# Expert gathers on GpSimd without the limit of eight in flight

## The chip, the cores and the metric

The kernel runs on the 8 cores of one Trainium2 chip, each with its own share of the tokens; the cores don't exchange data. The metric is the device time of the slowest core in microseconds, as the median of several runs. The engines are called PE or TensorE (matrix products), DVE or VectorE, ACT or ScalarE, POOL or GpSimd, and SP or SyncE; POOL, SP and ACT issue transfers (DMAs), which 16 DMA engines of the core carry out.

## The reference

One decoder layer over 512 tokens of width 1024 in float32: a gated short convolution and a differential attention side by side, merged and normalized to `x1`, and then a channel mixer that looks up single-neuron experts. The change touches only the mixer:

```python
q = (x1 @ w_pq) in 8 heads x 2 halves
s = q . sub_keys                                  # 128 keys for each half
s1, i1 = top_k(s[first half], 16); s2, i2 = top_k(s[second half], 16)
top_s, top_i = top_k(s1[:, None] + s2[None, :], 16)
e_idx = i1[top_i // 16] * 128 + i2[top_i % 16]    # 16 of 16384 experts for each token and head
g = softmax(top_s)
act = gelu(u_tab[e_idx] . x1)
y = sum over heads and k of (g * act) * v_tab[e_idx]
out = layernorm(alpha * x1 + y)
```

`u_tab` and `v_tab` hold 16384 rows of 1024 float32 each, so a row has 4,096 bytes.

## The kernel before

Each core owns 64 tokens. With two heads side by side they fill the 128 partitions, and the 8 heads make 4 "folds" (`FOLDS`). The first half of the time (class `Mixers`) streams the weights in panels of 128 x 1024 through a ring in SBUF of `SLOTS` = 24 rows, each a tile of 128 x 1024; SP issues these loads. The class `Peer` then uses the same 24 slots for the expert rows. For each fold, table (u first, then v) and place k of 16 there is one gather: an indirect DMA that brings each partition the table's row that the pick of this partition names, 128 rows of 4,096 bytes. That is 4 x 2 x 16 = 128 gathers, in the order that `self.order` lists: fold 0's 16 u, fold 0's 16 v, fold 1's 16 u, and so on. Gather n goes to slot (PANELS + n) mod 24 and adds 16 to a semaphore of its slot when it has landed.

Five places matter for the change:

- `Peer.pool` (lines 1014 to 1034) issues the gathers on POOL, one after the other; POOL has no other work from then on. Before an issue it waits for up to three things. The slot: for the first 24 gathers that the last panel in the slot has been used (lines 1017 to 1022), afterwards that the row of gather n - 24 has been used, by VectorE for a u row (`dotted`) or by TensorE for a v row (`added`, line 1025). The limit: from gather 8 on, that gather n - 8 has landed (lines 1026 to 1029). The picks: at the start of each group of eight u rows, that VectorE has picked that group's experts (line 1031).
- `pick` and `pick_fold` (from line 1160) find the 16 experts of each token and head of one fold on VectorE.
- `weigh_fold` (from line 1211) multiplies each landed u row with `x1` on VectorE and sums the products (line 1216, 16 times in a fold), and then makes the fold's weights and, at line 1227, a tile `diagonal` with which TensorE sums rows. It needs ScalarE's gelu of the 16 sums in between (line 1143).
- `Peer.tensor` (lines 1089 to 1102) takes the v rows of the fold as they land, eight matrix products for each, once that fold's `diagonal` is ready; `row` (line 977) makes VectorE and TensorE wait for the landing.
- VectorE's order is written out: picks of folds 0 and 1, then weights of fold 0, picks of fold 2, weights of fold 1, picks of fold 3, weights of folds 2 and 3 (lines 1230 to 1236). After TensorE's last sum a normalization and the store of 256 KB end the kernel (lines 1238 to 1245, 1008).

Of the kernel before, what the change touches and what calls it, by code (L numbers as in the profile page):

```python
# [55 lines left out]
N_KEYS = 128  # L56
TOPK = 16
GROUP = 8
IN_FLIGHT = 8


SLOTS = 24
# [228 lines left out]
class Mixers:  # L291
# [99 lines left out]
    def pool(self, pool):  # L391

        ring, a = self.shared.ring, self.a

        pool.dma_start(self.freq[:], a["freq"]).then_inc(self.tables_loaded, 16)
        pool.dma_start(self.freq_row[:], a["freq_row"].broadcast_to([P, HALF_ROT])).then_inc(self.tables_loaded, 16)
        pool.dma_start(self.own_position[:, 0:1].bitcast(I32), a["own_position"]).then_inc(self.tables_loaded, 16)
        for head in range(HEADS):
            pool.wait_ge(self.wk_hi_taken, head + 1)
            self.nc.gpsimd.tensor_tensor(self.wk_lo[:, head % 2], ring.panel(pool, FIRST[f"k{head}"]),  # L400
                                         self.wk_hi[:, head % 2].bitcast(F32), ALU.subtract).then_inc(self.wk_lo_taken, 1)
            if head == 3:
                pool.dma_start(self.shared.choose[:], a["choose"]).then_inc(self.gate_rows_loaded, 16)
                pool.dma_start(self.gate_rows[:], a["gate_b"].rearrange("o (r n) -> (o r) n", n=HALF)) \
                    .then_inc(self.gate_rows_loaded, 16)
        for n in range(TT):
            pool.wait_ge(self.rows_hi_taken, n + 1)
            self.nc.gpsimd.tensor_tensor(self.rows_lo[:, n], ring.panel(pool, FIRST["x_rows"] + n),  # L408
                                         self.rows_hi[:, n].bitcast(F32), ALU.subtract).then_inc(self.rows_lo_taken, 1)
# [535 lines left out]
class Peer:  # L945
# [68 lines left out]
    def pool(self, pool):  # L1014
        for n, (fold, table, k) in enumerate(self.order):

            if n < SLOTS:
                last_panel = PANELS - SLOTS + n
                if last_panel < FIRST["pq01"]:
                    pool.wait_ge(self.shared.ring.used, last_panel + 1)  # L1020
                else:
                    pool.wait_ge(self.pq_done, 2 if last_panel < FIRST["pq23"] else 4)
            else:
                before_fold, before_table, before_k = self.order[n - SLOTS]
                pool.wait_ge((self.dotted, self.added)[before_table], TOPK * before_fold + before_k + 1)
            if n >= IN_FLIGHT:

                landed = n - IN_FLIGHT
                pool.wait_ge(self.gathered[landed % SLOTS], 16 * (landed // SLOTS) + 16)
            if table == 0 and k % GROUP == 0:  # L1030
                pool.wait_ge(self.picked, (TOPK * fold + k) // GROUP + 1)
            self.nc.gpsimd.indirect_dma_start(  # L1032
                self.shared.ring.rows[:, self.slot(n)], None, self.a[("u_tab", "v_tab")[table]][0],
                bass.IndirectOffsetOnAxis(ap=self.expert[:, fold, k:k + 1], axis=0)).then_inc(self.gathered[n % SLOTS], 16)
# [343 lines left out]
```

## Time and profile before

| what | value |
| --- | --- |
| median of 3 runs (422.43 to 427.56) | 422.53 us |
| the profiled execution, its own time | 423.26 us |
| its span, first to last instruction, slowest core (core 4) | 421.4 us |
| spans of the cores 0 to 7 | 416.5, 410.6, 418.9, 412.5, 421.4, 419.0, 414.7, 420.6 us |
| TensorE's granted clock, mean of the cores | 0.826 to 0.856 of full speed |
| busy: PE, DVE, ACT, POOL | 67%, 50%, 15%, 41% of the span |
| bytes moved by this core's DMA engines | 128.57 MB, of which the gathers' queue 67.14 MB |
| first gather issued, last gather issued (core 4) | 200.9 us, 403.8 us |

The page and the views are of core 4 unless a row says otherwise, and times in them count from the span's start. A line such as `L1032` is a line of the kernel before. "Idle before" is the time in which an engine did nothing ahead of an instruction, with what ended it; an instruction is put down to the engine, while waits on semaphores pass in the engine's sequencer, which may be some instructions ahead of it.

### The profile page before, as it was taken

The page shows a single profiled execution, that of the slowest core. Times are in us where ns is not written, and L with a number is a line of the kernel's source. Part 1 is how long each engine was busy: PE and PEld are TensorE (multiplying, and loading weights), DVE is VectorE, ACT ScalarE, POOL GpSimd, SP SyncE. Part 2 cuts the span into 40 slices and gives each one's busy share as a digit, 9 for nine tenths or more (in the row PEclk, how much of TensorE's full clock was granted, in tenths as well). Part 3 has the DMA queues.
Part 4 walks back from the last instruction along what each step waited for, and adds up shares of the span by engine and source line. Part 5 has one row for each costly group of instructions (what it writes and reads, how often), then busy time and mean ns, then how long its engine had stood idle before and what let it go on. Part 6 is the DMA issues. An engine that isn't in the chain of part 4 may idle for free.

```text
span 421.4 us, 5104 instructions; the slowest of 8 cores (410.6 to 421.4 us)
## 1 busy us (share of the span) xinstructions
PE 283.9 (67%) x1998; PEld 173.9 (41%) x1998; DVE 208.8 (50%) x480; ACT 64.8 (15%) x108; POOL 172.1 (41%) x149
## 2 busy tenths in 40 slices
PE   5999999799999999998940666105840066500863
PEld 4587555597636885556510423002410032200431
DVE  1798967545210112233899910789327730089103
ACT  3433043312211112012150110001100000000100
POOL 3335131180000000000778764777667665476720
PEclk9599999989999999989965598655995559955698
DMA  6999999959899968995699999999999999999991
GB/s 172 318 333 341 323 340 343 340 201 343 267 335 334 348 248 310 324 339 240 213 310 328 297 308 334 336 324 362 308 338 317 322 309 333 320 302 341 315 341 49
DMA packets 29154, 128.57 MB, mean 305 GB/s; under 512 B 4025, under 2 KB 4669, under 8 KB 22218
## 3 DMA queue, kind: packets, MB, share of 16 engines
q0 software_dynamic: 18592, 67.14, 48.8%
q1 hardware_dynamic: 10240, 60.90, 42.6%
q8 instruction: 16, 0.26, 0.3%
q10 hardware_dynamic: 298, 0.20, 0.1%
q14 instruction: 8, 0.07, 0.1%
HBM read 127.96 MB, written 0.26 MB: 304 GB/s over the span
## 4 chain that ended last, share of the span: by engine, by line
PE 43%; DMA 39%; issue 10%; POOL 5%; DVE 2%; ACT 0%; POOLq 0%; DVEq 0%
DMA ring<-in_u_tab,expert 19%; DMA ring<-in_v_tab,expert 18%; PE proj L184 13%; PE proj L451 9%; PE scores L555 5%; POOL ring L1032 5%; PE proj L478 4%; PE scores L451 3%; PE turn L488 2%; DMA ring<-in_panels 2%; PE scores L503 2%; PE proj L572 2%; PE turn L281 1%; PE scores L465 1%; POOL wk_lo L400 1%
## 5 line engine op out<-in xcount | busy, mean ns | idle before, releaser
L1097 PE MATMUL scores<-ring,diagonal 128*64 128x256 f32 x512 | 78.9, 455 | 119.1 <-DVE diagonal L1227 96.0
L1032 POOL DMA_INDIRECT ring<-in_u_tab,expert x64 | 68.2, 1065 | 143.7 <-DVE expert L1201 107.8
L1216 DVE SCALAR_TENSOR_TENSOR ring<-ring,x_both 128x1024 f32<-128x1024 f32 x64 | 77.1, 1223 | 73.4 <-DMA ring<-in_u_tab,expert 72.7
L1097 PEld LDWEIGHTS scores<-ring,diagonal 128*64 128x64 f32 x512 | 39.5, 161 | 159.6 <-DVE diagonal L1227 79.5
L1032 POOL DMA_INDIRECT ring<-in_v_tab,expert x64 | 70.2, 1096 | 29.6 <-issue 19.5
L400 POOL TENSOR_TENSOR wk_lo<-ring,wk_hi 128x1024 fp32r<-128x1024 f32 x8 | 20.1, 2506 | 39.9 <-ACT wk_hi L632 39.8
L184 PE MATMUL proj<-ring,own 128*64 128x512 f32 x128 | 29.9, 621 | 0.0
L1143 ACT ACTIVATE weight<-dots 128x16 f32<-128x16 f32 x4 | 0.9, 215 | 143.7 <-DVE ring L1216 143.7
L478 PE MATMUL proj<-ring,own 128*64 128x128 f32 x256 | 16.2, 288 | 3.1 <-issue 3.1
L408 POOL TENSOR_TENSOR rows_lo<-ring,rows_hi 128x1024 fp32r<-128x1024 f32 x4 | 10.4, 2632 | 18.4 <-ACT rows_hi L658 18.4
L478 PEld LDWEIGHTS proj<-ring,own 128*64 128x64 f32 x256 | 15.4, 147 | 4.2 <-issue 4.2
L184 PEld LDWEIGHTS proj<-ring,own 128*64 128x64 f32 x128 | 9.3, 143 | 18.6 <-issue 18.6
L451 PE MATMUL proj<-x_hi,wk_hi 128*128 128x512 f32 x48 | 13.9, 423 | 3.0 <-ACT x_hi L665 3.0
L184 PE MATMUL proj<-ring,x1T 128*64 128x256 f32 x128 | 14.4, 381 | 0.5 <-issue 0.5
L451 PE MATMUL proj<-x_hi,wk_lo 128*128 128x512 f32 x48 | 13.9, 425 | 0.5 <-POOL wk_lo L400 0.5
L451 PE MATMUL proj<-x_lo,wk_hi 128*128 128x512 f32 x48 | 13.8, 422 | 0.0
L451 PEld LDWEIGHTS proj<-x_hi,wk_hi 128*128 128x128 f32 x48 | 9.3, 202 | 7.4 <-issue 5.6
L1242 DVE SCALAR_TENSOR_TENSOR x<-x,scores 128x256 f32<-128x256 f32 x2 | 0.8, 421 | 23.1 <-PE scores L1097 23.1
L792 DVE TENSOR_TENSOR kT<-kT,k_partner 128x512 f32<-128x512 f32 x8 | 11.8, 1479 | 0.3
L184 PEld LDWEIGHTS proj<-ring,x1T 128*64 128x64 f32 x128 | 9.4, 137 | 4.7 <-issue 0.9
L632 ACT ACTIVATE wk_hi<-ring 128x1024 fp32r<-128x1024 f32 x8 | 8.5, 1058 | 17.1 <-PE proj L451 9.2
L898 DVE TENSOR_TENSOR conv<-zT,conv_w 128x512 f32<-128x512 f32 x2 | 1.4, 692 | 19.6 <-ACT zT L716 19.6
(224 smaller groups left out, 401.0 us busy)
## 6 DMA issues: line engine op xcount, KB each, us to landing
ring<-in_panels SPq DMA_DIRECT2D x53, 1024.0 KB, 17.4
ring<-in_panels SPq DMA_DIRECT2D x6, 512.0 KB, 10.3
sub_keys<-in_sub_keys_columns SPq DMA_DIRECT2D x1, 1024.0 KB, 5.7
ring<-in_u_tab,expert POOLq DMA_INDIRECT x64, 11.6
ring<-in_v_tab,expert POOLq DMA_INDIRECT x64, 11.0
own<-in_own_columns SPq DMA_DIRECT2D x1, 256.0 KB, 16.3
mask<-in_mask SPq DMA_DIRECT2D x1, 256.0 KB, 26.2
x<-in_own_rows SPq DMA_DIRECT2D x1, 256.0 KB, 17.4
```

Of the source, the lines that this page charges most:

```text
L184: last = self.nc.tensor.matmul(out[OWN * half:OWN * half + OWN], left(c), panel[:, HALF * half + columns.start:HALF * half + columns.stop] ...
L400: self.nc.gpsimd.tensor_tensor(self.wk_lo[:, head % 2], ring.panel(pool, FIRST[f"k{head}"]), self.wk_hi[:, head % 2].bitcast(F32), ALU.sub ...
L408: self.nc.gpsimd.tensor_tensor(self.rows_lo[:, n], ring.panel(pool, FIRST["x_rows"] + n), self.rows_hi[:, n].bitcast(F32), ALU.subtract).t ...
L451: last = nc.tensor.matmul(out, by[:, P * c:P * c + P], x[:, c], start=(at == 0), stop=(at == len(order) - 1))
L478: nc.tensor.matmul(out[OWN * parity:OWN * parity + OWN, at], self.own[:, k], panel[:, P * k:P * k + P], start=(k == 0), stop=(k == DT - 1))
L488: last = nc.tensor.matmul(halo[TILE * tile:TILE * tile + TILE, at], self.halo_tile[:, k], panel[:, P * k:P * k + P], start=(k == 0), stop= ...
L555: last = nc.tensor.matmul(scores[:, c % 4], rows[:, tile, P * c:P * c + P], probs[:, tile], start=(n == 0), stop=(n == len(passes) - 1))
L632: nc.scalar.activation(self.wk_hi[:, head % 2], panel, ACT.Copy).then_inc(self.wk_hi_taken, 1)
L792: v_.tensor_tensor(self.kT[:, slot], self.kT[:, slot], self.k_partner[:], ALU.add).then_inc(self.k_ready, 1)
L1032: self.nc.gpsimd.indirect_dma_start(self.shared.ring.rows[:, self.slot(n)], None, self.a[("u_tab", "v_tab")[table]][0], bass.IndirectOffse ...
L1097: last = nc.tensor.matmul(self.sums[part][OWN * half:OWN * half + OWN], self.diagonal[:, fold % 2, k], rows[:, first:first + HALF // 2], s ...
L1216: v_.scalar_tensor_tensor(rows, rows, 1.0, self.x1_both[:], ALU.mult, ALU.mult, accum_out=self.dots[:, fold, k:k + 1]).then_inc(self.dotte ...
```

## The change

The limit goes: the constant and the wait for the gather eight places ahead to land. The waits for the slot and for the picks stay, and so do the order of the gathers, their slots and their semaphores. With 24 slots, at most 24 gathers can be in flight.

```diff
 GROUP = 8
-IN_FLIGHT = 8
...
                 before_fold, before_table, before_k = self.order[n - SLOTS]
                 pool.wait_ge((self.dotted, self.added)[before_table], TOPK * before_fold + before_k + 1)
-            if n >= IN_FLIGHT:
-
-                landed = n - IN_FLIGHT
-                pool.wait_ge(self.gathered[landed % SLOTS], 16 * (landed // SLOTS) + 16)
             if table == 0 and k % GROUP == 0:
                 pool.wait_ge(self.picked, (TOPK * fold + k) // GROUP + 1)
             self.nc.gpsimd.indirect_dma_start(
```

## Rows read from the trace of the kernel before

**Rows 1.** The page: busy tenths of the DMA engines in 40 slices of the span.

```profile
DMA  6999999959899968995699999999999999999991
```

**Rows 2.** The chain that ended last, from 195 us on: start, length (us), what.

```profile
by line: DMA ring<-in_u_tab,expert 34.5%; DMA ring<-in_v_tab,expert 33.0%; issue 17.1%; POOL ring L1032 8.4%; DVE x L1242 0.4%; PE scores L1064 0.3%; DVE x L255 0.3%; PE scores L1097 0.3%; DVE ln_stats L231 0.3%; DVE best L1175 0.2%; DVE x 
...
200.91 5.05 DMA ring<-in_u_tab,expert
...
224.49 8.71 DMA ring<-in_v_tab,expert
...
249.37 14.45 DMA ring<-in_u_tab,expert
...
403.83 10.06 DMA ring<-in_v_tab,expert
```

**Rows 3.** Windows of core 4: length, busy us by engine, clock, DMA share, GB/s.

```profile
120.00:150.00 30.00, 30.00 (x141) 19.52 (x138) 4.91 (x8) 5.44 (x10) 0.00 (x0) 1.00 1.00 350
205.00:250.00 45.00, 21.20 (x136) 11.28 (x136) 37.34 (x125) 10.18 (x21) 35.92 (x30) 0.70 0.98 313
215.00:230.00 15.00, 2.05 (x3) 0.33 (x1) 14.97 (x28) 4.27 (x8) 12.87 (x8) 0.50 0.98 325
230.00:240.00 10.00, 4.39 (x22) 2.79 (x24) 9.61 (x36) 1.50 (x2) 8.17 (x7) 0.50 0.94 301
250.00:400.00 150.00, 56.60 (x360) 28.42 (x360) 72.74 (x151) 4.80 (x8) 96.41 (x93) 0.68 0.99 325
```

**Rows 4.** Timeline of POOL, core 4: start, length (us), idle before and its releaser.

```profile
202.24 0.96 POOL L1032 DMA_INDIRECT ring<-in_u_tab,expert  x1 [0.30 <-issue]
...
222.21 1.98 POOL L1032 DMA_INDIRECT ring<-in_u_tab,expert  x1 [0.30 <-issue]
...
233.66 0.95 POOL L1032 DMA_INDIRECT ring<-in_v_tab,expert  x1 [0.30 <-issue]
...
259.13 0.94 POOL L1032 DMA_INDIRECT ring<-in_u_tab,expert  x1 [1.54 <-DMA ring<-in_v_tab,expert]
...
264.57 1.31 POOL L1032 DMA_INDIRECT ring<-in_u_tab,expert  x1 [0.34 <-issue]
...
353.94 0.94 POOL L1032 DMA_INDIRECT ring<-in_u_tab,expert  x1 [0.65 <-issue]
```

**Rows 5.** Line 1032, the gathers of core 4: its idle times (us, times) and landings.

```profile
  issue: 35.1, 93
  DMA ring<-in_v_tab,expert: 20.2, 19
  DMA ring<-in_u_tab,expert: 9.1, 13
  PE scores L1097: 0.7, 1
...
DMA to landing us min/median/max: 5.1/11.3/14.7
```

**Rows 6.** Windows of core 0, columns as in rows 3.

```profile
200.00:400.00 200.00, 88.39 (x512) 43.56 (x512) 110.07 (x274) 15.02 (x29) 137.90 (x125) 0.69 0.98 319
400.00:405.00 5.00, 4.30 (x34) 1.94 (x32) 0.00 (x0) 0.00 (x0) 0.82 (x1) 1.00 1.02 410
```

**Rows 7.** Windows of core 1, columns as in rows 3.

```profile
200.00:400.00 200.00, 90.61 (x541) 49.10 (x543) 109.31 (x273) 15.01 (x29) 129.96 (x123) 0.69 0.99 329
400.00:405.00 5.00, 4.22 (x39) 2.72 (x35) 1.16 (x4) 0.00 (x0) 0.00 (x0) 1.00 0.12 48
```

**Rows 8.** Core 4: VectorE's products (ns min/median/max), the last pick, TensorE's sums.

```profile
L1216 DVE SCALAR_TENSOR_TENSOR ring<-ring,x_both x64: 1217/1225/1227, 215.3 to 388.4; 128x1024 f32<-128x1024 f32 x64
...
298.24 0.17 DVE L1201 SCALAR_TENSOR_TENSOR expert<-picks 128x8 uint32<-128x8 f32 x1
...
289.49 10.77 PE L1097 MATMUL scores<-ring,diagonal 128*64 128x256 f32 x72 [24.88 <-DVE diagonal L1227]
```

**Rows 9.** The page: the DMA queue of GpSimd (packets, MB, share of 16 engines).

```profile
q0 software_dynamic: 18592, 67.14, 48.8%
```

## The prediction

> **What bounds the kernel now.** I read the times and the page's 40 slices first, each some 10.5 us long [rows 1]. The span of the slowest core, core 4, is 421.4 us; the profiled execution took 423.26 us, 1.9 us more around it, and the median of the three runs is 422.53 us, 0.998 of the profiled one. The reader is to see that the line of the DMA engines reads 9 in every slice from the 21st (211 us) on, but for the last one. The chain of waits for the part from 195 us says the same by name: 34.5% of it is gathers from u_tab in flight and 33.0% gathers from v_tab [rows 2]. Near its end the last gather is issued at 403.83 and lands 10.06 us later, at 413.89; the last sums, the normalization and the store follow.
>
> So the gather stage has three parts: 206.0 us until the first gather has landed (200.91 + 5.05), 207.9 us in which the other 127 land (until 413.89), and 7.5 us of tail; together 421.4. One gather is 128 rows of 4,096 bytes, 524,288 bytes, and one lands every 207.9/127 = 1.637 us, which is 320 GB/s. The windows of core 4 tell whether that is a full or a starved queue [rows 3]: from 250 to 400 the DMA engines were busy 0.99 of the time at 325 GB/s; from 205 to 250 they were at 0.98, and the only thin place is 230 to 240 with 0.94 and 301 GB/s. A wait that holds gathers back can cost only what lies in those missing hundredths.
>
> **What the removed wait does today.** The timeline of POOL shows three regimes [rows 4]. Until about 215 us the gathers go out every 1.25 us, as at 202.24: 0.95 us of issue after the 0.30 us that stand before every issue. Nothing held them. Around 222 us an issue takes 1.98 us instead of 0.94 and the pitch is 2.28 us, nearly two of VectorE's products of 1.225 us [rows 8], which fill VectorE in that stretch: POOL is held by VectorE, not by the removed wait. From 249.37 on (gather 32) idle times of 1 to 1.6 us appear that end with a gather's landing, as at 259.13. There the wait rules: gather 32 is issued at 249.37, lands 14.45 us later at 263.82 [rows 2], and gather 40 goes out at 264.57, eight places on. By the summary of the line [rows 5] POOL idled 20.2 + 9.1 = 29.3 us in 32 places for landings (and 35.1 us in 93 places for "issue", which is 93 times the 0.30 us and 7 us more). So the change does remove about 30 us, but of POOL's time.
>
> **What POOL's 30 us are worth.** They are worth what the DMA engines starve. A gather into an empty queue takes 5.05 us to land [rows 2] and one lands every 1.637 us, so three to four in flight keep the engines full. With the limit of eight, the median from issue to landing is 11.3 us [rows 5], that is seven intervals: more than enough. The thin place from 230 to 240 tells how few are too few: at 233.66 gather 20 is issued while gather 16 has just landed (224.49 + 8.71 = 233.20 in the chain), four in flight. But it comes from the stretch with a pitch of 2.28 us against 1.637, in which POOL never reached the limit, and before which (200 to 215) it went as fast as it can. Its loss, 45 us x 0.02 = 0.9 us from 205 to 250, stays. What the change can recover is the rest: 150 us x 0.01 = 1.5 us from 250 to 400. The shares are rounded to a hundredth, so the 1.5 may be anything from 0.75 to 2.25; if all gaps of the stage went, it would be 2.4 us with the 0.9.
>
> Not all of this is time. The engines of two cores draw on something that they share: core 0 moved 319 GB/s and core 1 329 over 200 us, 648 together, but from 400 to 405, with core 1 at 48 GB/s and all but done, core 0 went to 410 GB/s at a full share [rows 6, 7]. What one core leaves idle the other one partly uses, so a filled gap of one is partly taken from the other. I take half of the 1.5: 0.7 us, with 0 and 2.4 as ends. (The Trainium skill, HBM Reference, Specifications, says that the two cores of a domain share its bandwidth, some 716 GB/s or 358 for each. The trace agrees that a pair shares, at 648. By the page's 358 the stage's 67.1 MB would take 187 us instead of 208, but no depth of a queue is among its terms; the measured rate decides.)
>
> **What is late next.** The two waits that stay are the ring slot and the picks. A gather n needs the row of gather n - 24 used up. In the stretch from 250 to 264 VectorE waits for landings (gather 32, the first of the second fold, lands at 263.82), POOL's pitch is 1.25, and without the limit it reaches about gather 32 + 14.4/1.25 = 43 instead of 39 when gather 32 lands: 11 in flight. In the products that follow an issue takes 1.31 + 0.30 = 1.61 us, as at 264.57 [rows 4], about the landing interval, so the depth stays; in each later pause of VectorE it gains some 3 more. The slots allow that: TensorE uses each v row at landing or soon after, nine rows in the 10.77 us from 289.49, the others as they land [rows 8]; for gather 72 row 48 must be added, some time after 289.5, and POOL gets there near 303. The picks of the last fold are done at 298.24 [rows 8], gather 96 that needs them was issued at 353.94 [rows 4], and an advance of up to 16 gathers or 26 us still stays behind that. So POOL runs 10 to 18 gathers ahead, the last issue comes near 385 instead of 403.83, and the landings stay where they are. That each gather then spends some 20 us in the queue costs nothing: the order of the gathers is unchanged, and no other transfer that someone waits for is queued behind them until the store of the result, which comes after the last landing. POOL's own issues can meet VectorE's products at other moments, but the products are as long with POOL busy beside them as without: 1217 to 1227 ns over all 64 [rows 8]. Cost of the advance: 0.
>
> **Sum.** 423.26 - 0.7 = 422.6 us for the profiled execution, times 0.998 = 421.8 us for the median. A measurement of this kernel tells a change from none at about 2%, 8.5 us; this one is far below that.
>
> **Rivals.**
> *No effect at all (422.5 us).* The 0.01 is rounding or comes from the engines themselves, or slots bind at once. For it: the summary has a slot wait already, 0.7 us behind TensorE [rows 5]. Against: only one.
> *A deeper queue raises the rate.* If gathers went at the 350 GB/s that the panels reach at a share of 1.00 from 120 to 150 us [rows 3], 67.1 MB would take 192 us instead of 208: 16 us less, 406 us. For it: same engines, same memory. Against: the rate doesn't follow the depth in the trace. With POOL behind, from 215 to 230, it is 325 GB/s; with eight in flight, from 250 to 400, it is 325 as well [rows 3].
> *Slower: the two cores of a pair drift apart.* Today core 1 has 329/648 = 0.508 of the pair and its bytes take 204 us; core 0 then has 2.0 MB left, at 410 GB/s 5 us: 209 us in all. If the unlimited queues gave the core that is ahead 0.53, it would need 195 us, the other would have 7.6 MB left, 18.5 us alone: 214 us, 4.9 us more, 427.4 us for the median. It decides from 0.508 on, and costs over 2% from about 0.55. For it: the early core has the larger share already, and alone a core can't use what two can [rows 6, 7]. Against: the queues of both are full now (0.98 and 0.99), so more waiting gathers give neither a better claim.
> *Slower: POOL gets stuck inside an issue.* Queue 0 carried 18,592 packets [rows 9], 144 for each gather (128 rows and 16 for the semaphore) or 9 on each engine; 8 gathers in flight are 72 on an engine, 24 would be 216, and no row shows more than some 72. If there is less room, POOL waits inside the instruction; should that hold VectorE for an interval at each product, a fold costs VectorE 16 x (1.225 + 1.637) = 45.8 us and a pick of 8.75 us (it begins about when the sums do, at 289.49, and ends at 298.24 [rows 8]), 54.5 us against 32 x 1.637 = 52.4 us of landings; with two folds that have a pick behind them 4.3 us more, 426.8 us. Against: POOL's issue is long only while VectorE works. (The Trainium skill, Debugging Trainium Hangs, Descriptor Overflow, names a store of 16 KiB in a partition for the Pool queue that too many descriptors can overrun. With the 16 bytes of one descriptor that DMA: Bandwidth & Descriptors gives in its terms, I estimate 1,024 places, and 216 would fit; no row here shows it.)
>
> **How the numbers follow.** Forecast 0.66, no effect 0.15, a higher rate 0.04, drift of a pair 0.10, POOL stuck 0.05. The forecast's own range is 420 to 423 us. To hold the time 8 times in 10 the range reaches over both slower cases at their worked prices and a part of the higher rate: 417.5 to 427.5. Faster by over 2%: 0.03 (most of the higher rate). Slower by over 2%: half of the drift and a part of the stuck POOL, 0.07. Within 2%: 0.90.
>
> **What would show it.** Right: POOL's idle for landings near 0 and slot waits in its place; the last issue near 385; the median from issue to landing about 20 us; one landing still every 1.6 us; DMA share 0.99 to 1.00 from 250 to 400 at about 325 GB/s; VectorE's products at 1.22 us. Wrong: a rate above 335 GB/s with both cores of a pair running, the two cores of a pair ending their gathers further apart than the 5 us worked out above, or issues longer than the 2.0 us of today.

## The result

The changed kernel is slower: the ratio to before is 1.0063 with an interval of 1.0042 to 1.0085, or 2.7 us (1.8 to 3.6). The medians of all 17 runs of each are 424.59 and 422.29 us; runs taken out as disturbed are not in the ratio, nor in any other ratio here. The time lies in the range that was given, but it moved the other way than forecast. The profiled execution took 423.53 us, with a span of 421.7 us; the slowest core of it is core 2, and that is the core that the rows below show, against core 4 in the rows of before. Lines of `kernel.py` have moved: L1027 is the gathers' line (L1032 before).

What was said of POOL came true. The first view is the line of the gathers in the changed kernel: POOL's idle times (us, times), and the time from issue to landing; the second POOL's timeline, where gather 96 goes out and where the last one does.

```profile
  issue: 35.7, 117
  DVE ring L1211: 2.5, 3
  PE scores L1092: 2.1, 7
...
DMA to landing us min/median/max: 4.5/18.0/37.8
```

```profile
337.15 1.53 POOL L1027 DMA_INDIRECT ring<-in_u_tab,expert  x1 [0.30 <-issue]
338.99 0.95 POOL L1027 DMA_INDIRECT ring<-in_u_tab,expert  x1 [0.30 <-issue]
...
378.56 0.95 POOL L1027 DMA_INDIRECT ring<-in_v_tab,expert  x1 [0.75 <-DVE ring L1211]
380.69 1.75 POOL L1027 DMA_INDIRECT ring<-in_v_tab,expert  x1 [1.18 <-DVE ring L1211]
```

The landings are gone from the list of what POOL waited for ([rows 5] had 29.3 us of them), 4.6 us of slot waits stand in their place, the last issue comes at 380.69 instead of 403.83 [rows 2], and a gather is 18.0 us on its way instead of 11.3 (medians). No issue takes longer than 1.99 us.

The middle of the stage is fuller, too. The windows of the changed kernel's core 2, columns as in [rows 3]:

```profile
205.00:250.00 45.00, 20.29 (x128) 10.39 (x124) 35.09 (x108) 9.17 (x18) 35.86 (x31) 0.70 0.99 321
250.00:400.00 150.00, 47.76 (x310) 23.17 (x312) 72.78 (x151) 4.80 (x8) 103.11 (x92) 0.67 1.00 329
```

From 250 to 400 the share is 1.00 at 329 GB/s, against 0.99 at 325 in [rows 3] (and in core 2 itself before the change, too). The time is lost in what follows. Here is the view of the DMA queues for 15 us up to the last sums, in 40 slices of 0.375 us; first core 4 of the kernel before:

```profile
DMA  8999899798999999989899999998975522213100
GB/s 328 361 328 273 251 251 317 262 295 273 317 393 360 371 328 317 306 284 382 360 393 459 382 459 404 393 448 350 382 317 229 208 109 120 98 76 131 66 22 0
```

and core 2 of the changed kernel:

```profile
DMA  9788776676765555333331111111110000002000
GB/s 361 306 306 295 284 295 262 284 295 284 317 262 219 218 208 208 142 142 142 131 131 55 44 66 44 66 44 55 55 44 33 22 33 22 22 33 66 33 22 11
```

The reader is to see two shapes of an end. Before, the engines are full for 10 us and then run dry within 5. After, the share comes down in steps, from 7 or 8 tenths in the first microseconds over 5 and 3 to 1, and for the last 5 us some 11 to 66 GB/s trickle in. The chain of waits of core 2 puts a single piece there, and TensorE's timeline shows the last v rows of the kernel landing one by one, long after all was issued:

```profile
380.69 33.56 DMA ring<-in_v_tab,expert
```

```profile
395.51 9.84 PE L1092 MATMUL scores<-ring,diagonal 128*64 128x256 f32 x64 [30.16 <-DVE diagonal L1222]
405.51 1.08 PE L1092 MATMUL scores<-ring,diagonal 128*64 128x256 f32 x8 [0.15 <-DMA ring<-in_v_tab,expert]
...
411.80 1.08 PE L1092 MATMUL scores<-ring,diagonal 128*64 128x256 f32 x8 [0.17 <-DMA ring<-in_v_tab,expert]
413.06 1.08 PE L1092 MATMUL scores<-ring,diagonal 128*64 128x256 f32 x8 [0.17 <-DMA ring<-in_v_tab,expert]
414.29 1.08 PE L1092 MATMUL scores<-ring,diagonal 128*64 128x256 f32 x8 [0.15 <-DMA ring<-in_v_tab,expert]
```

The first eight rows of the fold were used in the 9.84 us from 395.51; they landed from 393.59 to 404.22, so TensorE had caught up with the landings by the eighth. Before each of the rest it idles for 0.15 to 0.18 us, and it is a landing that ends the idle: one every 1.26 us until 414.25, in a stretch in which the DMA engines together were busy under four tenths of the time.

### The profile page after: what moved, and what is told of

Its sections match the earlier page's. It is cut to its first block, busy times and chain, and to the rows that moved or that the text cites. A ratio compares the mean times of both kernels' runs of the same rounds, so it can differ in the third digit from the quotient of the medians.

```text
span 421.7 us, 4991 instructions; the slowest of 8 cores (413.8 to 421.7 us)
## 1 busy us (share of the span) xinstructions
PE 276.5 (66%) x1998; PEld 170.9 (41%) x1998; DVE 209.6 (50%) x480; ACT 64.7 (15%) x108; POOL 178.8 (42%) x149
## 4 chain that ended last, share of the span: by engine, by line
PE 40%; POOL 24%; DMA 22%; issue 9%; DVE 2%; ACT 0%; SPq 0%; DVEq 0%; POOLq 0%
POOL ring L1027 24%; PE proj L183 13%; DMA ring<-in_v_tab,expert 12%; DMA ring<-in_u_tab,expert 8%; PE proj L450 7%; PE scores L554 5%; PE proj L477 4%; DMA ring<-in_panels 3%; PE scores L450 3%; PE turn L487 2%; PE scores L502 2%; PE proj L571 2%; PE turn L280 1%; PE scores L464 1%; PE proj L459 0%
## 5 line engine op out<-in xcount | busy, mean ns | idle before, releaser
L1092 PE MATMUL scores<-ring,diagonal 128*64 128x256 f32 x512 | 75.4, 436 | 126.7 <-DVE diagonal L1222 107.4
L1027 POOL DMA_INDIRECT ring<-in_u_tab,expert x64 | 68.0, 1063 | 127.5 <-DVE expert L1196 108.3
L1092 PEld LDWEIGHTS scores<-ring,diagonal 128*64 128x64 f32 x512 | 37.7, 155 | 165.4 <-DVE diagonal L1222 89.9
L1027 POOL DMA_INDIRECT ring<-in_v_tab,expert x64 | 77.0, 1203 | 21.1 <-issue 18.0
L183 PE MATMUL proj<-ring,own 128*64 128x512 f32 x128 | 28.3, 594 | 1.5 <-issue 1.5
L450 PE MATMUL proj<-x_lo,wk_hi 128*128 128x512 f32 x48 | 12.6, 394 | 0.4 <-DVE x_lo L761 0.3
L450 PE MATMUL proj<-x_hi,wk_lo 128*128 128x512 f32 x48 | 12.6, 394 | 0.2 <-POOL wk_lo L399 0.2
L810 DVE CUSTOM_DVE_ANT_0 scores_in<-scores,mask 128x512 f32<-128x512 f32 x8 | 5.2, 688 | 10.5 <-PE scores L502 10.3
```

The costliest lines, as they stand in the source:

```text
L183: last = self.nc.tensor.matmul(out[OWN * half:OWN * half + OWN], left(c), panel[:, HALF * half + columns.start:HALF * half + columns.stop] ...
L450: last = nc.tensor.matmul(out, by[:, P * c:P * c + P], x[:, c], start=(at == 0), stop=(at == len(order) - 1))
L1027: self.nc.gpsimd.indirect_dma_start(self.shared.ring.rows[:, self.slot(n)], None, self.a[("u_tab", "v_tab")[table]][0], bass.IndirectOffse ...
L1092: last = nc.tensor.matmul(self.sums[part][OWN * half:OWN * half + OWN], self.diagonal[:, fold % 2, k], rows[:, first:first + HALF // 2], s ...
```

## What the 16 engines do

A gather has landed when its semaphore has got 16 increments, one from each DMA engine. The trace holds the time of each increment for four of the eight cores (three in one run), so the spread from the first to the last engine of one gather can be read off directly. The table gives its mean over each 16 gathers in order, u and v of fold 0, then of fold 1, and so on, in us; it is worked out from those times for the kernels of this study:

```
run             cores       u0    v0    u1    v1    u2    v2    u3    v3
before          4,5,6,7    3.6   5.8   6.5   6.1   5.9   6.0   6.4   4.3
no limit        0,1,2,3    3.6   4.6   7.2   8.6   9.8  10.1  11.9  12.4
no limit, again 4,6,7      3.9   6.0   9.1   9.9  12.5  13.4  16.3  15.6
limit 5         0,1,2,3    2.0   2.4   2.5   2.3   2.7   2.4   2.0   1.9
limit 7         4,5,6,7    3.5   4.5   4.5   5.0   4.4   5.0   4.8   3.7
limit 10        4,5,6,7    3.3   6.6   8.9   9.2   9.7   9.4   9.7   6.6
limit 12        0,1,2,3    3.4   4.7   6.5   8.8  10.6  11.5  12.3  11.0
limit 16        0,1,2,3    3.7   5.3   7.2   8.7   9.8  10.1  12.8  13.1
not in last 32  0,1,2,3    3.5   4.5   5.9   6.5   6.5   6.0   7.5   8.7
last 32 only    4,5,6,7    3.2   6.1   9.8  11.4  12.7  13.7   5.8   3.8
last 32, again  4,5,6,7    4.0   6.0   8.7  10.5  12.0  12.2   5.9   4.2
last 16 only    4,5,6,7    3.7   6.7  10.2  12.1  13.9  14.8  15.7   2.7
48 to 79 only   4,5,6,7    3.5   5.3   7.8   6.6   6.4   6.3   9.0   9.2
```

With the limit of eight the engines stay some 6 us apart, from the second fold on. Without it the spread grows through the whole stage, to 12.4 us in the profile of the changed kernel and 15.6 us in a second one. The engines that are ahead finish their 1,024 rows (8 of each gather) first and stop; the others drain what is left, and they don't speed up by much. In the middle of the stage an engine carries its 8 rows of a gather in the 1.6 us in which one gather lands, 20 GB/s; the last one, all but alone at the end, takes 1.26 us, 26 GB/s. Being alone is not what gives it the 26: before the change the last five gathers of core 4 land 1.25 us apart as well, and from 406 to 409 all 16 are at work there at some 400 GB/s together (the view above). So of the room that 15 engines leave, the last one gains about a quarter of its own rate, and the rest is lost to this core. (The Trainium skill, DMA: Bandwidth & Descriptors, says under why a DMA increments its semaphore by 16 that the engines finish independently and that the semaphore counts them. The trace agrees, and the spread is the size of it. The same page, under latency and other measured facts, says that engines 7 and 15 are usually slower than the others; these traces don't tell which engine an increment came from, so whether it is these is open.)

This became theory A: the limit's use is not to spare POOL or the queue but to hold the fast DMA engines back to the slow ones. Its measure in the runs below is the end share: the DMA share in the window of the last 10 us before the last sums, taken for each core and averaged over the eight. It was 0.69 before and 0.375 after. Two rivals: B, that a deeper queue costs in the stage itself, and C, that the cost comes from the first three folds, where the depth meets VectorE's picks and products. The two windows of the cores shown above, 10 us and then 190 us of the stage, first before, then after:

```profile
403.93:413.93 10.00, 7.86 (x60) 3.40 (x56) 0.00 (x0) 0.00 (x0) 0.84 (x1) 1.00 0.72 275
210.90:398.90 188.00, 71.78 (x441) 35.95 (x438) 105.52 (x250) 13.59 (x25) 126.97 (x117) 0.67 0.99 322
```

```profile
404.25:414.25 10.00, 8.67 (x64) 3.88 (x64) 0.00 (x0) 0.00 (x0) 0.00 (x0) 1.00 0.17 70
207.10:399.30 192.20, 65.72 (x420) 32.33 (x418) 105.91 (x250) 13.59 (x25) 137.35 (x120) 0.67 1.00 328
```

## Experiments

All runs were timed in five rounds against the kernel before on the same chip: limits 5, 12, 16 and "but for the last 32" on one chip, all later runs on a second one, so neighbours in the table need not be from the same chip. The summary, with the end share and the share of the middle (from 10 us after the first issue to 15 us before the last sums, mean of eight cores of one profile each), in the order of the end share:

| kernel | ratio to before | interval | end share | middle |
| --- | --- | --- | --- | --- |
| limit 5 | 1.0219 | 1.0178 to 1.0261 | 0.84 | 0.965 |
| limit 8 in the last 16 | 1.0017 | 0.9986 to 1.0048 | 0.79 | 0.980 |
| limit 7 | 1.0015 | 0.9983 to 1.0047 | 0.77 | 0.981 |
| limit 8 in the last 32, again | 0.9978 | 0.9949 to 1.0008 | 0.74 | 0.986 |
| limit 8 in the last 32 | 0.9992 | 0.9957 to 1.0027 | 0.71 | 0.983 |
| before (limit 8 in all) | 1 | | 0.69 | 0.988 |
| limit 10 | 1.0028 | 0.9993 to 1.0062 | 0.59 | 0.984 |
| limit 8 in gathers 48 to 79 | 1.0015 | 0.9986 to 1.0044 | 0.52 | 0.992 |
| limit 8 but for the last 32 | 1.0025 | 1.0002 to 1.0047 | 0.49 | 0.991 |
| limit 12 | 1.0033 | 1.0010 to 1.0056 | 0.39 | 0.994 |
| no limit, again | 1.0058 | 1.0023 to 1.0094 | 0.38 | 0.991 |
| no limit (the change) | 1.0063 | 1.0042 to 1.0085 | 0.375 | 0.996 |
| limit 16 | 1.0040 | 1.0016 to 1.0065 | 0.34 | 0.993 |

**Other depths.** The limit is set to 5, 7, 10, 12 and 16.

```diff
-IN_FLIGHT = 8
+IN_FLIGHT = 5
```

> Theory A, drift of the DMA engines: the 16 engines of a core carry their rows of each gather at slightly different rates, a gather lands with its slowest engine, and the limit holds the fast ones back to it; without a limit they run ahead, finish early, and the slow ones drain alone at the end. Its measure is the DMA share in the 10 us ahead of a core's last sums, mean of the 8 cores: 0.69 before, 0.375 after. With a limit of 5 the end share rises to 0.75 or more and the end costs less; the share of the middle falls below the 0.988 of before, to some 0.97, as three to four are needed to keep the engines full. Ratio to before 0.995 to 1.01. Rival B, a deeper queue costs in the stage itself (longer issues, a lower rate): a shallower one is faster in the middle, 325 GB/s and more, ratio 0.99 to 0.995, end share as before.

> Theory A with starvation as its other side: limit 5 gave an end share of 0.825 and a middle of 0.965, limit 8 gave 0.69 and 0.988. With 7 the end share is 0.72 to 0.78, the middle 0.980 to 0.987, spread some 4 to 5 us, ratio 0.998 to 1.006. Rival B, only depth costs: ratio 0.998 to 0.999.

> Theory A: between 8 and 12: end share 0.45 to 0.6, middle 0.992, spread at the end some 8 us, ratio 1.000 to 1.003. Rival B: 1.001, end share 0.69.

> Theory A: the end share lies between, 0.40 to 0.55, the middle at 0.995, ratio 1.002 to 1.006. Rival B: ratio 1.001 to 1.003, the middle's rate between before and after, end share 0.69 as before.

> Theory A: the engines drift as far as they do without a limit, since about 10 gathers of 1.6 us are all that the end of after shows: end share 0.36 to 0.42, ratio 1.005 to 1.007, the same as after. Rival B: half way in depth, ratio 1.003 to 1.005, end share 0.69.

Upwards from 8 it went the way theory A says: the end share falls with the limit, 0.59, 0.39, 0.34, and the spread at the end grows from 4.3 to 6.6, 11.0 and 13.1 us. Its sizes were missed in places: the end shares of 12 and 16 lie just below what was expected, the middle of 10 is 0.984 where 0.992 was, and limit 16 was expected at the 1.005 to 1.007 of no limit and measured 1.0040. Rival B's end share of 0.69 was not seen with any limit above 8, nor is the stage itself slower: the middle moves 324 to 328 GB/s in the mean of the cores with 10, 12, 16 and no limit, 323 before. The ratios rise in the same order (1.0028, 1.0033, 1.0040 for 10, 12 and 16), but neighbours can't be told apart by their intervals, and limit 10 was timed on the other chip; of these only 12 and 16 stand clear of before.

Limit 5 tells the other side, and I had it wrong by much: 1.0219 where 0.995 to 1.01 stood. Its end is the cleanest of all, with a spread of 1.9 us, but the middle is starved. The summary of its gathers' line, core 4, and a window of 150 us:

```profile
  DMA ring<-in_v_tab,expert: 15.7, 17
  DMA ring<-in_u_tab,expert: 12.1, 14
...
DMA to landing us min/median/max: 6.0/7.6/8.4
```

```profile
250.00:400.00 150.00, 45.63 (x324) 21.63 (x322) 72.67 (x151) 4.98 (x9) 95.35 (x89) 0.72 0.98 308
```

A gather there takes 7.6 us from issue to landing. With five allowed one can then land every 7.6/5 = 1.52 us at the best, hardly less than the 1.6 us at which the engines are full, and what an issue loses to VectorE isn't made up: the middle's share is 0.965 in the mean of the cores, and core 4 moves 308 GB/s, against 325 in [rows 3]. Limit 7 came as expected, end share 0.77 and middle 0.981, and its ratio is not to be told from before.

**No limit for the last 32 gathers.**

```diff
-            if n >= IN_FLIGHT:
+            if IN_FLIGHT <= n < 96:
```

> The limit of 8 holds for the gathers up to 95 and is gone for the last 32. Theory A: the engines are together at gather 95 and have only a quarter of the stage to drift: end share 0.50 to 0.65, ratio 1.000 to 1.004. Rival C, the cost comes from the first three folds, where the depth meets the picks and the products of VectorE: ratio 1.000, end share 0.69, as before.

The end share fell to 0.49 and the spread grew from 6.0 us to 8.7 in the last fold; the ratio is 1.0025, just clear of 1 (the end share was expected at 0.50 or more). So a part of the cost arises in the last quarter alone, where rival C has none.

**The limit for the last 32 gathers only.**

```diff
-            if n >= IN_FLIGHT:
+            if n >= 96:
```

> No limit up to gather 95, the limit of 8 from gather 96 on. Theory A, drift of the DMA engines: the engines are some 10 us apart at gather 96 as in after; the limit then halts the fast ones until the slow ones are within eight gathers, so the spread from first to last engine of a gather falls from 10 to some 6 us over the last 32 gathers, the end share rises from 0.375 to 0.6 or more, and a part of the loss moves into the stage. Ratio 1.000 to 1.004, below the 1.0063 of after. Rival C, the cost comes from the first three folds, where the depth meets picks and products: ratio 1.005 to 1.007 as after, whatever the end share.

> The run with the limit of 8 for the last 32 gathers again, to narrow its interval. Theory A: end share 0.65 to 0.75, ratio 0.997 to 1.002; a version faster than before would show as below 0.998.

> The changed kernel again, as the yardstick of this chip: theory A end share 0.33 to 0.42, middle 0.995 and more, ratio 1.004 to 1.008; if the ratio is below 1.002 the order of limits 12, 16 and none says nothing.

This is the run that decides. For three folds the kernel is the changed one, and the spread grows as there, to 13.7 us. Then the limit comes back, and POOL's timeline of core 4 shows what it does, at gather 96:

```profile
329.49 1.14 POOL L1032 DMA_INDIRECT ring<-in_v_tab,expert  x1 [0.30 <-issue]
349.74 0.94 POOL L1032 DMA_INDIRECT ring<-in_u_tab,expert  x1 [19.12 <-issue]
351.61 0.94 POOL L1032 DMA_INDIRECT ring<-in_u_tab,expert  x1 [0.92 <-DMA ring<-in_v_tab,expert]
```

POOL stands for 19.12 us, until the slow engines have caught up to gather 88. (The view names no releaser for this wait, but gather 96 may not go before gather 88 has landed, and the last of that one's 16 increments comes at 348.99.) In the table the spread goes from 13.7 to 5.8 and 3.8 us. The price is in the stage: in core 4 the share is 1.00 from 250 to 340 and 0.96 from 340 to 400.

```profile
250.00:340.00 90.00, 27.33 (x178) 13.22 (x176) 51.40 (x115) 3.31 (x6) 63.24 (x58) 0.68 1.00 327
340.00:400.00 60.00, 24.61 (x172) 11.83 (x170) 21.40 (x36) 1.50 (x2) 32.91 (x32) 0.75 0.96 318
```

The end share is back at 0.71, and the time is that of before, 0.9992, with the changed kernel at 1.0058 on the same chip; the intervals (0.9957 to 1.0027, 1.0023 to 1.0094) touch by 0.0004. Set side by side, without the detour over before, the two are clearly apart: nine runs with the limit for the last 32 have a median of 422.71 us, seven of the changed kernel timed along with them 425.87, and their means differ by 2.7 us (1.6 to 3.7). The second time it was 0.9978 (0.9949 to 1.0008), which touches neither 1.0023 nor the 1.0042 of the 17 runs. Rivals B and C fall: with no limit at all in three folds, a queue as deep as that of the changed kernel, nothing is lost.

**Shorter, and elsewhere.** Two more places for the limit, the last 16 gathers and 32 in the middle:

```diff
-            if n >= IN_FLIGHT:
+            if n >= 112:
...
+            if 48 <= n < 80:
```

> The limit of 8 holds for the last 16 gathers only. Theory A: the spread grows to some 13 us until gather 112 and is then taken back, to 6 us or less over the last 16; end share 0.55 to 0.7; ratio 0.998 to 1.003. If the limit works by something else than the spread at the end, 16 limited gathers of 128 leave the ratio at 1.005 or more.

> The limit of 8 holds for gathers 48 to 79 only, as many as in the run with the last 32. Theory A: the spread falls to some 6 us in the middle and grows again to 9 or 10 over the last 48; end share 0.40 to 0.5; ratio 1.002 to 1.006. If it is the number of limited gathers that counts and not their place, the ratio is that of the run with the last 32, 0.999.

Their spreads went as expected: with the last 16 the spread falls from 15.7 to 2.7 us; with the limit in the middle it falls to 6.3 us and grows again to 9.2. Both end shares, 0.79 and 0.52, came out higher than the expectations had them. Their times, 1.0017 and 1.0015, decide little: both intervals hold 1 and reach past the 1.0042 at which that of the changed kernel begins. That of the last 16 ends at 1.0048, below the 1.005 at which something other than the spread would have been at work; that of the middle holds both 0.999 and 1.002, so by the time it is open whether the place of the limited gathers counts or only their number. With the last 16 the middle's share is 0.980, 0.016 below the changed kernel's, so there the halt itself has a price.

## Why the prediction was wrong

- *What bounds the kernel*: right for the stage up to some 15 us before the last sums. There the DMA engines are at 0.99 to 1.00, and core 2 moves 329 GB/s from 250 to 400. It isn't right for the end.
- *POOL's 30 us and its advance*: right in kind and size. Landing waits gone, slot waits of 4.6 us, last issue at 380.69 (385 was said), 18 us on the way (20 was said), VectorE's products still at a median of 1225 ns (1292 at most). The advance went further than the 10 to 18 gathers that were said: at its deepest 24 are in flight, as many as there are slots.
- *The gain of 0.7 us, at most 1.5 us from the middle*: about right. The middle's share rose from 0.988 to 0.996, 1.5 us of some 190, in the first profile and to 0.991 in the second, 0.6 us.
- *"That each gather then spends some 20 us in the queue costs nothing", and so "cost of the advance: 0"*: this is the step that failed. I reckoned with one queue that serves gathers in order, one every 1.637 us. There are 16, one for each engine, each with 8 rows of every gather; without a limit each runs at its own pace. The end share fell by 0.31, 3.1 us of the last 10. Together with the 0.6 to 1.5 us gained in the middle that makes 1.6 to 2.5 us lost, where 1.8 to 3.6 were measured. Counted over the whole stage, from the first issue to the last sums, an engine is idle for 7.9 us in the mean of the cores before, and for 9.9 and 10.7 us in the two profiles without the limit, 2.0 and 2.8 us more; with the limit for the last 32 it is 8.7 and 7.8 us.
- *"Three to four in flight keep the engines full"*: wrong as well. With five the middle has 0.965 and the kernel loses 2.2%. I took the time of the first gather, which meets an empty queue, 5.05 us, where with five in flight the median is 7.6 us.
- *No effect*: excluded by the interval. *A higher rate*: 326 GB/s in cores 0 and 1, no. *POOL stuck*: no issue above 1.99 us. *Drift of a pair*: cores 0 and 1 came together rather than apart, 326 GB/s for both where [rows 6, 7] had 319 and 329. The sign that I gave, ends over 5 us apart, tells nothing: the last sums of cores 2 and 3 begin 8.0 us apart, but did so by 6.5 us before the change. The windows of core 0 and of core 1 after:

```profile
200.00:400.00 200.00, 76.19 (x508) 38.62 (x506) 111.91 (x282) 15.02 (x29) 138.64 (x127) 0.69 0.99 326
```

```profile
200.00:400.00 200.00, 80.22 (x526) 41.55 (x522) 113.22 (x285) 15.02 (x29) 137.66 (x127) 0.68 0.99 326
```

The rival had a drift in it, and the arithmetic of it (who is ahead finishes early, who is left can't use the room) is what happens; but it is between the engines of one core. The last slices of before, which the page shows as one digit and the finer view as a fall over 5 us, had it in them.

Open: whether it is the same engines that lag in every run, and why. Within one run the lag can last: in core 2 of the changed kernel the last increment of each gather from 97 on comes later than the last but one of the next gather, so, if an engine takes its rows in order, one engine was last in all of the last 31. It need not be a slow engine, though: a row of 4,096 bytes takes 159 ns in the median, in the middle of the stage as at the end, and the mean of 198 ns from 250 to 400 comes from rows that take far longer (one in twenty over 450 ns); the end may just go to the engine that had most of these, which no run here tells from a slower engine. Open as well is whether the limit for the last 32 gathers alone is faster than before: 0.9992 and 0.9978 point there, both intervals hold 1.

## What to carry to other kernels

A transfer that is spread over 16 engines ends with the last of them. Here a deep queue of such transfers let the engines drift apart, and the end paid for it. A limit on what is in flight was a way to keep them together: it was enough that it held for the last 32 of 128 gathers; at five it starved the engines, while seven can't be told from eight. Before calling a saturated queue's depth worthless, look at how it runs dry: the last 15 us in fine slices show in one view whether the engines stop together.

## What was not expected

- Sixteen engines with the same number of rows each drift apart by 12 to 16 us in some 210 us when only the 24 slots tie them, and by some 6 us with eight gathers in flight, 2 us with five.
- An engine left alone gains little: 26 GB/s, against 20 GB/s for each of 16 in the middle of the stage, and about what each has from 406 to 409 us before the change, with all 16 at work.
- A limit of five costs 2.2%, though the first gather lands 5.05 us after its issue and one lands every 1.637 us: in core 4 the quickest landing of that run takes 6.0 us and the median 7.6.
